# Four blocks of the second layer's memory keys, taken out of a scan and put behind it

## The chip, the cores and the metric

The kernel runs on one core of one Trainium2 chip. The metric is device time in microseconds (us), from one launch to its end. A core has a matrix engine (TensorE, "PE" in the profile; its weight loads are "PEld"), a vector engine (VectorE, "DVE"), a scalar engine (ScalarE, "ACT"), a general engine (GpSimd, "POOL") and a queue engine that starts the transfers of the weights (SyncE, "SP"). Each runs its own list of instructions in order, and they wait for each other at semaphores.

## The reference

Two blocks of two layers each, on 256 tokens of width 2048, all in float32. The first layer of the first block is a state space mixer (S5), cut here to what matters; its projections, its scan, its gate and its output projection are the stretch that the change touches. In the second block every layer attends to 256 memory rows through keys and values that depend on the inputs alone, so that the kernel can make them at any time before.

```python
def s5_mixer(x, w_in, ..., w_glu, b_glu, w_out):
    u, z = jnp.split(x @ w_in, 2, axis=-1)
    ...
    _, _, h_r, h_i = lax.associative_scan(_complex_linear_combine, (ar, ai, bu_r, bu_i), axis=0)
    y = einsum(c_re, h_r) - einsum(c_im, h_i) + d_skip * u
    g = jax.nn.gelu(y)
    y = g * jax.nn.sigmoid(g @ w_glu + b_glu)
    return (y * jax.nn.silu(z)) @ w_out

x = layer_norm(DEEPNORM_ALPHA * x + y, ln_g[layer], ln_b[layer])

def memory_cross_attention(h, m, w_q, w_kv, w_o, q_g, k_g):       # layer i, m = rms_norm(mem, g[i])
    kv = (m @ w_kv).reshape(b, nm, 2, N_X_HEADS, X_HEAD_DIM)
    k = rms_norm(kv[:, :, 0], k_g)                                # keys: the first 512 columns
    v = kv[:, :, 1]                                               # values: the last 512 columns
    ...
```

## The kernel before, in words

All weights come as blocks of 1 MB (128 x 2048 float32 in SBUF). SP fetches them in one fixed order into a ring of four slots. Every matrix product is done in split form: ACT casts a block to a high part `wH` (L1522, two instructions), DVE subtracts to get the low part `wL` (L2170, two instructions), and PE multiplies high by high, high by low and low by high. There are two slots for split weights, so ACT may cast block n+1 only when PE is done with block n-1. `one_block` on PE, on ACT and on DVE is one such step: PE multiplies block n, while ACT and DVE split block n+1. A group of blocks with one kind of result is a `Dense`: in style "feat" a chunk of two blocks fills one accumulator bank (matmuls at L1015, 48 for a block), in style "tok" a chunk fills two banks (L992, 24 for a block).

The start of the program runs thus. After the projection u, a scan over 16 pairs q = 0 to 15 (`s5_steps`). In each pair DVE does two steps: step A multiplies the inputs by cosine and sine (L2593 to L2599), step B runs four scans, rotates back and hands the states to PE (L2605 to L2615; after every second pair also `s5_sum`, L2578). For each pair POOL makes the phases (L815 to L822), ACT turns them into sine and cosine (`s5_trig`, L1753 to L1756), and PE makes inputs (L1238) and outputs (L1251). Before every second pair POOL also spreads the next small matrices (`widen`, L801 and L804), PE transposes them (`s5_turn`, L1226) and ACT copies them out (`s5_turned`, L1761).

Between these steps stand fillers, taken one by one from a list `items`: the blocks of the projection z (8), then for each layer l the transposes of the normalized memory (`turn_steps`, 4 steps; DVE L2143), its keys `kv_mem[l][0]` (4 blocks) and its values `kv_mem[l][1]` (4 blocks): 32 items, one ahead of the scan, one behind it, and 30 in it. The table `S5_FILL` says how many fillers come after each of the 32 steps (A of pair 0, B of pair 0, A of pair 1 and so on); PE, ACT and DVE all use it. The key for a chunk is copied out by ACT into `mem_kT`.

Behind the scan: GELU on ACT and its split (L1767, L1512, L2162), the gate `s5_glu` (4 blocks; sigmoid L1810, products L2629 and L2631, split again at L1512 and L2162), the output projection `s5_out` (8 blocks; DVE adds the residual at L2396 and takes statistics at L2401 in each of four chunks), then the layer norm (DVE L2033 to L2099, PE transposes L942, ACT L1494, DVE L2110) and the next projection `kv_cmp`.

Of the kernel before, what the change touches and what calls it, by code (L numbers as in the profile page):

```python
# [33 lines left out]
P = 128  # L34
# [3 lines left out]
FT = D // P  # L38
# [9 lines left out]
NH = 16  # L48
# [99 lines left out]
def program(nc, a, out):  # L148
    ctx = ExitStack()
    with ctx:  # L150
# [22 lines left out]
        geluH = hidL[:, 8:16, :]  # L173
        with ExitStack() as over:
# [202 lines left out]
        kv_mem = [(feat(a["w_xkv_2"][l], 0, XH, joined=False), tok(a["w_xkv_2"][l], 1, 1, 4)) for l in range(DEPTH)]  # L377
        glu_at = columns(a["a_w_glu"][0], 8, 2 * P)
        s5_glu = Dense(plan, lambda i, c, b: glu_at(c), 8, 2 * P, 1, 4, "feat")
        s5_out = tok(a["a_w_out"][0], 0, 4, 2, 2)  # L380
        kv_cmp = [feat(a["kv_w"], 4 * k, KVH) for k in range(2)]
# [139 lines left out]
        inputs_at = {id(s5_glu): (geluH, geluL), id(ab_out): (hidH, outL), id(c_out): (hidL, outL)}  # L521
# [20 lines left out]
        S5_FILL = [1] * 29 + [0, 1, 0]  # L542
# [53 lines left out]
        def into(H, L, first, n):  # L596
# [4 lines left out]
            (gT, 8, geluH, geluL, 0), (glT, 8, actH, actL, 0), (oT, NH, actH, actL, 0), (rgT, H8, hidH, outL, 0),  # L601
# [43 lines left out]
        def _(sp):  # L645
# [40 lines left out]
            for ph in (*kv_mem[0], *kv_mem[1], s5_glu, s5_out, *kv_cmp):  # L686
                stream(ph)
# [205 lines left out]
        def _(pe):  # L893
# [75 lines left out]
            def one_block(ph, i, c, b, turn_call=None, splits=(), hidden_before=None, late=None, tiles=None):  # L969
# [9 lines left out]
                if ph.style == "tok":  # L979
                    last_k = ph.blocks * ph.kt - 1  # L980
                    if i == 0 and c == 0 and splits:
                        pe.wait_ge(act_l, split_steps(splits[0]) + b + 1)
# [284 lines left out]
            def mem_turn(l):  # L1267

                if l == 1:
# [3 lines left out]
            items = join(block_steps(s5_z), *(join(mem_turn(l), block_steps(kv_mem[l][0], TURN_MEM[l]),  # L1273
                                                   block_steps(kv_mem[l][1])) for l in range(DEPTH)))
# [7 lines left out]
            next(items)  # L1282
            pe.wait_ge(act_l, split_steps(S_GELU + 1))
            dense(s5_glu)
            dense(s5_out, splits=[S_GLU])
            late = open_norm(TURN_LN1)
# [166 lines left out]
        def _(act):  # L1453
# [331 lines left out]
            def mem_keep(ph, dst):  # L1785

                if ph.style == "feat":
# [3 lines left out]

            items = join(
                block_steps(s5_z, lambda i, c, src: act.activation(
                    zT5[:, bass.ds(i * 4 + 2 * c, 2), :], src, ACT.Silu)),
                *(join(turn_steps(TURN_MEM[l], G_MEM + 16 * l), mem_keep(kv_mem[l][0], mem_kT[:, l]),
                       mem_keep(kv_mem[l][1], mem_v[:, l])) for l in range(DEPTH)))
# [7 lines left out]
            drain_chunk(act, kv_mem[1][1], 0, 0, mem_v_out(mem_v[:, 1]))  # L1804

# [12 lines left out]
            await_chunks(act, kv_mem[1][1])  # L1818
            split(S_GLU, glu_mixed)
            dense(s5_out)  # L1820
            root_of_mean_square(LN1, 1)
            norm_out(TURN_LN1, 0)


# [1108 lines left out]
```

## Time and profile before

| | |
|---|---|
| median of 3 runs | 3727.26 us (3722.67 to 3729.48) |
| profiled execution, span | 3725.2 us |
| PE busy | 3584.0 us (96%) |
| DVE busy | 2215.2 us (59%) |
| ACT busy | 1653.5 us (44%) |
| POOL busy | 234.2 us (6%) |
| scan: first A step of DVE to the last B step | about 92.4 to 321.5 us |

The profiled execution has no time of its own beside its span; it lies 2.1 us under the median of the runs. The busy shares are means over the whole program. In the scan the picture is another one, so the rows further down are taken from that stretch and from the 100 us behind it.

### The profile page before, as it was taken

Reading aid. Unit: us, or ns where it says so; the run is one execution under the profiler, and the core shown is the slowest. Engines: PE = TensorE matmul, PEld = TensorE weight load, DVE = VectorE, ACT = ScalarE, POOL = GpSimd, SP = SyncE. Lnnn points to the kernel's source line nnn. Section 1 sums busy time; section 2 is a strip of 40 time slices with the busy share of each in tenths; the row PEclk is TensorE's granted clock in tenths of the full one; section 3 lists DMA queues with packets and bytes.
Section 4 is the critical chain, followed back from the end, with each engine's and each line's share of the span. In section 5 each row is a group of like instructions: output and inputs, shape, how many; then the busy total and the mean of one; then the engine's idle time right before and its main releaser. Section 6 shows DMA issues by size and latency. Waiting matters only on the chain.

```text
span 3725.2 us, 47989 instructions
## 1 busy us (share of the span) xinstructions
PE 3584.0 (96%) x20133; PEld 3079.3 (83%) x20133; DVE 2215.2 (59%) x2908; ACT 1653.5 (44%) x2272; POOL 234.2 (6%) x236
## 2 busy tenths in 40 slices
PE   7888999999999999999999999999989999999999
PEld 6767788998987887888888888888877888888887
DVE  5997644555656655666555555555656655455554
ACT  4444434655645433454434434444433544344343
POOL 3562000000010020000000000000000000000000
PEclk9999999999999999999999999999999999999999
DMA  7334566555555664456656666566433566666664
GB/s 208 102 102 152 146 191 171 143 152 144 140 184 154 182 166 140 136 158 170 192 192 186 187 191 184 188 177 175 136 102 127 145 184 181 199 183 188 192 185 147
DMA packets 859479, 613.12 MB, mean 165 GB/s; under 512 B 10402, under 2 KB 752401, under 8 KB 858240
## 3 DMA queue, kind: packets, MB, share of 16 engines
q1 hardware_dynamic: 857168, 602.24, 55.3%
q0 software_dynamic: 2096, 7.81, 0.8%
q8 instruction: 159, 2.61, 0.3%
q14 instruction: 56, 0.46, 0.0%
HBM read 607.85 MB, written 2.16 MB: 164 GB/s over the span
## 4 chain that ended last, share of the span: by engine, by line
PE 83%; DVE 9%; ACT 3%; POOL 2%; issue 1%; SPq 0%; DMA 0%; DVEq 0%; ACTq 0%
PE acc L1003 27%; PE acc L992 26%; PE acc L1005 14%; PE acc L1015 10%; DVE wL L2170 3%; PE psC L1195 2%; PE psA L1164 1%; ACT wH L1522 1%; PE psA L1140 1%; DVE arena L2605 1%; PE psB L1178 1%; POOL arena L815 1%; DVE act L2143 0%; ACT arena L1494 0%; POOL mem_v L801 0%
## 5 line engine op out<-in xcount | busy, mean ns | idle before, releaser
L2170 DVE TENSOR_TENSOR wL<-ring,wH 128x1024 fp32r<-128x1024 f32 x1128 | 1346.6, 1235 | 976.5 <-ACT wH L1522 975.1
L1522 ACT CAST wH<-ring 128x1024 fp32r<-128x1024 f32 x1128 | 1126.5, 1047 | 1106.1 <-PE acc L1005 528.6
L1003 PE MATMUL acc<-act,wH 128*128 128x512 f32 x4480 | 1595.2, 400 | 8.9 <-DVE wL L2170 7.2
L1005 PE MATMUL acc<-act,wL 128*128 128x256 f32 x4480 | 1257.0, 281 | 0.0
L1003 PEld LDWEIGHTS acc<-act,wH 128*128 128x128 f32 x4480 | 843.7, 188 | 220.0 <-DVE wL L2170 9.0
L1005 PEld LDWEIGHTS acc<-act,wL 128*128 128x128 f32 x4480 | 848.3, 189 | 2.7 <-issue 1.9
L1015 PE MATMUL acc<-act,wH 128*128 128x256 f32 x2560 | 482.8, 290 | 14.7 <-DVE wL L2170 14.7
L1015 PEld LDWEIGHTS acc<-act,wH 128*128 128x128 f32 x2560 | 408.9, 195 | 19.6 <-DVE wL L2170 16.3
L992 PE MATMUL acc<-wH,act 128*128 128x512 f32 x1152 | 372.1, 399 | 8.8 <-DVE act L2162 7.7
L992 PE MATMUL acc<-wH,hidH 128*128 128x512 f32 x960 | 368.8, 393 | 6.9 <-DVE wL L2170 5.0
L1015 PE MATMUL acc<-act,wL 128*128 128x256 f32 x1280 | 366.5, 286 | 0.0
L992 PE MATMUL acc<-wL,hidH 128*128 128x512 f32 x896 | 349.3, 390 | 0.0
L992 PE MATMUL acc<-wH,hidL 128*128 128x512 f32 x832 | 325.6, 391 | 0.2
L992 PEld LDWEIGHTS acc<-wH,act 128*128 128x128 f32 x1152 | 219.2, 190 | 60.5 <-issue 11.7
L1015 PEld LDWEIGHTS acc<-act,wL 128*128 128x128 f32 x1280 | 250.1, 195 | 0.0
L992 PE MATMUL acc<-wL,act 128*128 128x512 f32 x576 | 226.5, 393 | 0.0
L992 PEld LDWEIGHTS acc<-wH,hidH 128*128 128x128 f32 x960 | 180.6, 188 | 49.8 <-DVE wL L2170 9.4
L992 PEld LDWEIGHTS acc<-wL,hidH 128*128 128x128 f32 x896 | 168.7, 188 | 34.1
L992 PEld LDWEIGHTS acc<-wH,hidL 128*128 128x128 f32 x832 | 156.7, 188 | 33.9 <-DVE wL L2170 1.1
L1693 ACT ACTIVATE score<-score,neg_max 128x256 f32<-128x256 f32 (+2 forms) x144 | 62.2, 433 | 171.4 <-DVE neg_max L2368 119.0
L992 PEld LDWEIGHTS acc<-wL,act 128*128 128x128 f32 x576 | 109.9, 191 | 23.9 <-issue 1.7
L581 DVE TENSOR_TENSOR arena<-arena,acc 128x512 f32<-128x512 f32 x52 | 35.8, 688 | 151.1 <-ACT arena L575 151.1
(357 smaller groups left out, 2734.1 us busy)
## 6 DMA issues: line engine op xcount, KB each, us to landing
ring<-in_w_ffn_in SPq DMA_DIRECT2D x176, 1024.0 KB, 5.8
ring<-in_w_ffn_out SPq DMA_DIRECT2D x88, 1024.0 KB, 5.1
ring<-in_b_w_in SPq DMA_DIRECT2D x64, 1024.0 KB, 6.3
ring<-in_w_in_ab SPq DMA_DIRECT2D x56, 1024.0 KB, 5.5
ring<-in_w_in_c SPq DMA_DIRECT2D x48, 1024.0 KB, 5.8
ring<-in_kv_w SPq DMA_DIRECT2D x24, 1024.0 KB, 5.7
ring<-in_a_w_in SPq DMA_DIRECT2D x16, 1024.0 KB, 7.4
ring<-in_w_xkv SPq DMA_DIRECT2D x16, 1024.0 KB, 5.2
```

Of the source, the lines that this page charges most:

```text
L815: chain.add(pool.tensor_scalar(cos[:, k, :], time_row, ssm[:, 3, 4 * i + j + k:4 * i + j + k + 1], None, ALU.mult))
L992: ins = pe.matmul(pair[:, m, :], x[:, k, rows], w[:, t, :], start=k == 0 and n == 0, stop=k == last_k and n == 2)
L1003: pe.matmul(bank.rearrange("p (h t) -> p h t", h=2), high[:, t, :], act2[:, t, :, :], start=t == 0, stop=False)
L1005: ins = pe.matmul(bank[:, T:2 * T], low[:, t, :], xH[:, t, :], start=False, stop=t == ph.kt - 1)
L1015: ins = pe.matmul(dst, w[:, t, f * P:(f + 1) * P], x[:, t, :], start=t == 0 and n == 0, stop=t == ph.kt - 1 and n == 2)
L1140: ins = pe.matmul(mean_bank(u)[:, j:j + 1], squares[j], mean_of[:, 0:1], start=True, stop=True)
L1164: ins = pe.matmul(psA[:, n % 2, at:at + K], u["q"][:, m * P:(m + 1) * P], u["k"][:, 0:K], start=True, stop=True)
L1178: ins = pe.transpose(psB[0:w, to:to + P], score[:, n % 2, at + kt * P:at + kt * P + w], ident[:, :])
L1195: ins = pe.matmul(psC[:, o * T + first:(o + 1) * T], u["v"](kt, o), probT[0:w, n % 2, kt * T:(kt + 1) * T - first], start=u["first"] and k ...
L1522: act.copy(wH[:, split_slot, cols], ring[:, slot, cols]).then_inc(h_made, 1)
L1693: act.activation(s, s, ACT.Exp, bias=neg_max[:, n % 2, m:m + 1], accum_out=denom[:, n % 2, m:m + 1]).then_inc(exp_ready, 1)
L2170: dve.tensor_tensor(wL[:, split_slot, cols], ring[:, slot, cols], wH[:, split_slot, cols].bitcast(F32), ALU.subtract).then_inc(l_made, 1)
```

## The change

The keys of the second layer, four blocks, are no longer fillers of the scan. They become three small groups `held`, each block a chunk of its own (`single`): two blocks between the scan and the gate, one between gate and output projection, one between output projection and layer norm. The scan keeps 28 items, 26 of them in it, and `S5_FILL` gets four more zeros: after step B of pairs 2, 5, 8 and 12. Since the keys need the transposed memory in `actH`, `actL` until then, the split of the gate's result goes to `hidH` instead. The values of the second layer are now the first to use the second transposed memory, and wait for all of it (`await_turn`). SP fetches the blocks in the new order. The number of blocks, matmuls, casts and low parts stays as it was; key copies on ACT are four of one tile instead of two of two tiles.

```diff
+        gluL, gluH = hidH[:, 0:8, :], hidH[:, 8:16, :]
...
-        kv_mem = [(feat(a["w_xkv_2"][l], 0, XH, joined=False), tok(a["w_xkv_2"][l], 1, 1, 4)) for l in range(DEPTH)]
+        def single(w, first, tiles):
+            at = columns(w, FT, P)
+            return Dense(plan, lambda i, c, b: at(first + c), FT, P, 1, tiles, "feat")
+        kv_mem = [(feat(a["w_xkv_2"][0], 0, XH, joined=False), tok(a["w_xkv_2"][0], 1, 1, 4)),
+                  (None, tok(a["w_xkv_2"][1], 1, 1, 4))]
+        held = [single(a["w_xkv_2"][1], 0, 2)]
         s5_glu = Dense(plan, lambda i, c, b: glu_at(c), 8, 2 * P, 1, 4, "feat")
+        held.append(single(a["w_xkv_2"][1], 2, 1))
         s5_out = tok(a["a_w_out"][0], 0, 4, 2, 2)
+        held.append(single(a["w_xkv_2"][1], 3, 1))
...
-        S5_FILL = [1] * 29 + [0, 1, 0]
+        S5_FILL = [1, 1, 1, 1, 1, 0] * 3 + [1] * 7 + [0, 1, 1, 1, 0, 1, 0]
...  (PE)
+            dense(held[0])
             pe.wait_ge(act_l, split_steps(S_GELU + 1))
             dense(s5_glu)
+            dense(held[1])
             dense(s5_out, splits=[S_GLU])
+            dense(held[2])
             late = open_norm(TURN_LN1)
...  (ACT)
             split(S_GELU, gelu_done)
             drain_chunk(act, kv_mem[1][1], 0, 0, mem_v_out(mem_v[:, 1]))
+            one_block(held[0], 0, 0, 0, None)
+            held_key(held[0], 0, 0)
+            one_block(held[0], 0, 1, 0, None)
+            held_key(held[0], 1, 1)
...
             dense(s5_glu, glu_gate)
-            await_chunks(act, kv_mem[1][1])
+            one_block(held[1], 0, 0, 0, None)
             split(S_GLU, glu_mixed)
+            held_key(held[1], 0, 2)
             dense(s5_out)
+            one_block(held[2], 0, 0, 0, None)
             root_of_mean_square(LN1, 1)
+            held_key(held[2], 0, 3)
...  (DVE)
             split(S_GELU)
+            split_weights_after(held[0], 0, 0, 0)
+            split_weights_after(held[0], 0, 1, 0)
...
+            split_weights_after(held[1], 0, 0, 0)
             dve.wait_ge(glu_mixed, 2)
             split(S_GLU)
             residual(s5_out, ALPHA)
+            split_weights_after(held[2], 0, 0, 0)
             layer_norm(LN1, 0, TURN_LN1)
```

What stands in DVE's row in the scan, from the end of step B of pair 2 to the filler of step A of pair 3. Before:

```order
L2615 TENSOR_TENSOR arena<-arena 128x512
L2170 TENSOR_TENSOR wL<-ring,wH 128x1024 x2
L2593 TENSOR_TENSOR arena<-psA,arena 128x512
L2594 TENSOR_TENSOR arena<-psA,arena 128x512
L2595 TENSOR_TENSOR arena<-psA,arena 128x512
L2596 TENSOR_TENSOR arena<-psA,arena 128x512
L2598 TENSOR_TENSOR arena<-arena 128x512
L2599 TENSOR_TENSOR arena<-arena 128x512
L2170 TENSOR_TENSOR wL<-ring,wH 128x1024 x2
```

And now, where the lines of DVE's code stand 29 further down (L2644 was L2615, L2199 was L2170):

```order
L2644 TENSOR_TENSOR arena<-arena 128x512
L2622 TENSOR_TENSOR arena<-psA,arena 128x512
L2623 TENSOR_TENSOR arena<-psA,arena 128x512
L2624 TENSOR_TENSOR arena<-psA,arena 128x512
L2625 TENSOR_TENSOR arena<-psA,arena 128x512
L2627 TENSOR_TENSOR arena<-arena 128x512
L2628 TENSOR_TENSOR arena<-arena 128x512
L2199 TENSOR_TENSOR wL<-ring,wH 128x1024 x2
```

The pair of low parts between the two pairs of the scan is gone, and step A of pair 3 follows step B of pair 2 at once; the same holds after pairs 5, 8 and 12.

DVE's row at the end of the output projection, from the low parts in its last chunk to the first rows of the layer norm (L2396 residual, L2033 to L2047 statistics, L2099 normalized rows). Before:

```order
L2170 TENSOR_TENSOR wL<-ring,wH 128x1024 x4
L2396 SCALAR_TENSOR_TENSOR xtok<-xtok,acc 128x2x512
L2401 BN_STATS stats<-xtok 128x6 x2
L2033 BN_AGGR moments<-stats 128x2 x2
L2038 COPY mean_sq<-moments 128x2
L2047 RECIPROCAL rstd<-root 128x2
L2099 TENSOR_SCALAR xtok<-xtok,moments,rstd 128x512 x8
```

And now:

```order
L2199 TENSOR_TENSOR wL<-ring,wH 128x1024 x4
L2425 SCALAR_TENSOR_TENSOR xtok<-xtok,acc 128x2x512
L2430 BN_STATS stats<-xtok 128x6 x2
L2199 TENSOR_TENSOR wL<-ring,wH 128x1024 x2
L2062 BN_AGGR moments<-stats 128x2 x2
L2067 COPY mean_sq<-moments 128x2
L2076 RECIPROCAL rstd<-root 128x2
L2128 TENSOR_SCALAR xtok<-xtok,moments,rstd 128x512 x8
```

Two low parts now stand between the residual's statistics and the layer norm.

## Rows read from the trace of the kernel before

**Rows 1.** The page: span, busy time of each engine with its share.
```profile
span 3725.2 us, 47989 instructions
PE 3584.0 (96%) x20133; PEld 3079.3 (83%) x20133; DVE 2215.2 (59%) x2908; ACT 1653.5 (44%) x2272; POOL 234.2 (6%) x236
```
**Rows 2.** Four pairs of the scan: stretch, length, busy PE, PEld, DVE, ACT, POOL, clock.
```profile
194.40:209.40 15.00, 15.00 (x106) 12.63 (x105) 14.80 (x19) 6.25 (x8) 8.43 (x6) 1.00 0.47 141
209.40:225.40 16.00, 14.35 (x71) 10.62 (x70) 15.48 (x20) 6.25 (x8) 13.02 (x10) 0.89 0.47 131
...
240.30:253.90 13.60, 8.31 (x43) 5.06 (x42) 13.35 (x23) 5.43 (x13) 9.42 (x9) 0.75 0.00 1
...
297.40:310.30 12.90, 12.90 (x69) 9.51 (x68) 12.80 (x19) 8.11 (x9) 6.26 (x5) 1.00 0.49 163
```
**Rows 3.** DVE's waits, 92.4 to 323.8 us: total, times, longest.
```profile
DVE arena L2593 <- ACT arena L1756: 3.3, 8, 1.0
```
**Rows 4.** Timeline of DVE in the scan: start, us, instructions, idle before.
```profile
198.61 3.45 DVE L2170 TENSOR_TENSOR wL<-ring,wH 128x1024 fp32r<-128x1024 f32 x2
...
213.11 3.89 DVE L2170 TENSOR_TENSOR wL<-ring,wH 128x1024 fp32r<-128x1024 f32 x2
...
222.62 2.36 DVE L2170 TENSOR_TENSOR wL<-ring,wH 128x1024 fp32r<-128x1024 f32 x2
225.47 0.69 DVE L2593 TENSOR_TENSOR arena<-psA,arena 128x512 f32<-128x512 f32 x1 [0.49 <-ACT arena L1756]
...
238.11 1.65 DVE L2143 SCALAR_TENSOR_TENSOR act<-acc,colsB,act 128x256 fp32r<-128x256 f32 x4
```
**Rows 5.** Timeline of POOL beside the filler at 213.11.
```profile
215.90 2.03 POOL L801 TENSOR_SCALAR mem_v<-score,state_half 128x128 f32<-128x128 f32 x1
...
219.32 0.73 POOL L804 TENSOR_SCALAR mem_v<-probT,group_half 128x128 f32<-128x128 f32 x1
```
**Rows 6.** Timelines of PE and ACT behind that.
```profile
220.10 0.92 PE L1226 MATMUL psB<-ident,mem_v 128*128 128x128 f32 x4 [1.65 <-POOL mem_v L804]
...
221.06 0.58 ACT L1761 COPY spare<-psB 128x512 f32<-128x512 f32 x1 [8.87 <-PE psB L1226]
...
223.44 0.63 ACT L1753 ACTIVATE arena<-arena 128x512 f32<-128x512 f32 x1
...
224.62 0.72 ACT L1756 ACTIVATE arena<-arena,consts 128x512 f32<-128x512 f32 x1
```
**Rows 7.** Matmuls of L1015 alone in one block: length, busy PE, PEld, clock.
```profile
59.90:66.05 6.15, 6.01 (x48) 5.81 (x48) 1.00 0.62 171
```
**Rows 8.** Timeline of PE: outputs of the last pair, then two waits behind the scan.
```profile
321.55 3.63 PE L1251 MATMUL psC<-arena,spare 128*32 128x256 f32 x16 [7.57 <-DVE arena L2615]
...
358.23 0.77 PE L992 MATMUL acc<-wH,act 128*128 128x512 f32 x1 [3.87 <-DVE act L2162]
...
409.51 1.97 PE L942 MATMUL psA<-ident,xtok 128*128 128x128 f32 x8 [4.92 <-DVE xtok L2099]
```
**Rows 9.** Timelines of ACT and DVE between gate and output projection.
```profile
354.40 0.98 ACT L1810 ACTIVATE arena<-acc,colsA 128x256 f32<-128x256 f32 x2 [2.89 <-PE acc L1015]
...
356.86 2.36 DVE L2162 TENSOR_TENSOR act<-arena,act 128x1024 fp32r<-128x1024 f32 x2
```
**Rows 10.** Busy time by stretch: first and second chunk of the output projection.
```profile
358.20:371.99 13.79, 13.76 (x49) 11.19 (x50) 6.08 (x6) 3.60 (x4) 3.75 (x5) 0.80 0.72 250
371.99:382.87 10.88, 10.88 (x49) 9.01 (x48) 7.13 (x8) 4.00 (x4) 0.00 (x0) 1.00 0.61 217
```
**Rows 11.** Timeline of DVE from the output projection's last chunk into the layer norm.
```profile
400.32 2.36 DVE L2170 TENSOR_TENSOR wL<-ring,wH 128x1024 fp32r<-128x1024 f32 x2 [1.77 <-ACT wH L1522]
...
405.88 1.29 DVE L2401 BATCH_NORM_STATS2 stats<-xtok 128x6 f32<-128x512 f32 x2
407.30 0.38 DVE L2033 BATCH_NORM_AGGREGATE moments<-stats 128x2 f32<-128x24 f32 x2
...
408.45 3.74 DVE L2099 TENSOR_SCALAR xtok<-xtok,moments,rstd 128x512 f32<-128x512 f32 x8
```

More of the change, by code:

```diff
@@ L520, in program @@
         cross_units = {id(layers[l][1]): xat[l] for l in range(DEPTH)}
-        inputs_at = {id(s5_glu): (geluH, geluL), id(ab_out): (hidH, outL), id(c_out): (hidL, outL)}
+        inputs_at = {id(s5_glu): (geluH, geluL), id(s5_out): (gluH, gluL), id(ab_out): (hidH, outL), id(c_out): (hidL, outL)}
         for _, xo_, parts_ in layers:
@@ L600, in program @@
         SPLITS = [(src, n, *into(H, L, first, n)) for src, n, H, L, first in (
-            (gT, 8, geluH, geluL, 0), (glT, 8, actH, actL, 0), (oT, NH, actH, actL, 0), (rgT, H8, hidH, outL, 0),
+            (gT, 8, geluH, geluL, 0), (glT, 8, gluH, gluL, 0), (oT, NH, actH, actL, 0), (rgT, H8, hidH, outL, 0),
             (nqT, H8, hidH, outL, H8), (dqT, NH, hidL, outL, 0))]
@@ L685, in _ @@
             stream(s5_z)
-            for ph in (*kv_mem[0], *kv_mem[1], s5_glu, s5_out, *kv_cmp):
+            for ph in (*kv_mem[0], kv_mem[1][1], held[0], s5_glu, held[1], s5_out, held[2], *kv_cmp):
                 stream(ph)
@@ L980, in one_block @@
                     last_k = ph.blocks * ph.kt - 1
+                    if turn_call is not None and b == 0:
+                        await_turn(pe, turn_call)
                     if i == 0 and c == 0 and splits:
@@ L1271, in mem_turn @@
                 yield from turn_steps(TURN_MEM[l], hs, RMS_MEM)
-            items = join(block_steps(s5_z), *(join(mem_turn(l), block_steps(kv_mem[l][0], TURN_MEM[l]),
-                                                   block_steps(kv_mem[l][1])) for l in range(DEPTH)))
+            items = join(block_steps(s5_z), mem_turn(0), block_steps(kv_mem[0][0], TURN_MEM[0]),
+                         block_steps(kv_mem[0][1]), mem_turn(1), block_steps(kv_mem[1][1], TURN_MEM[1]))
             pe.wait_ge(cols_copied, 3)
@@ L1790, in mem_keep, with held_key @@
                 return block_steps(ph, mem_v_out(dst) if ph is not kv_mem[-1][1] else None)
+            def held_key(ph, c, at):
+                drain_chunk(act, ph, 0, c, lambda i, c, src: act.activation(
+                    mem_kT[:, 1, at:at + 1, :], src[:, 0:1, :], ACT.Identity))
             items = join(
@@ L1794, in _ @@
                     zT5[:, bass.ds(i * 4 + 2 * c, 2), :], src, ACT.Silu)),
-                *(join(turn_steps(TURN_MEM[l], G_MEM + 16 * l), mem_keep(kv_mem[l][0], mem_kT[:, l]),
-                       mem_keep(kv_mem[l][1], mem_v[:, l])) for l in range(DEPTH)))
+                turn_steps(TURN_MEM[0], G_MEM), mem_keep(kv_mem[0][0], mem_kT[:, 0]),
+                mem_keep(kv_mem[0][1], mem_v[:, 0]), turn_steps(TURN_MEM[1], G_MEM + 16),
+                mem_keep(kv_mem[1][1], mem_v[:, 1]))
             s5_trig(0)
@@ L2616, in s5_steps @@
                     yield
-            items = join(block_steps(s5_z), *(join(turn_steps(TURN_MEM[l], G_MEM + 16 * l),
-                                                   *(block_steps(ph) for ph in kv_mem[l])) for l in range(DEPTH)))
+            items = join(block_steps(s5_z), turn_steps(TURN_MEM[0], G_MEM), *(block_steps(ph) for ph in kv_mem[0]),
+                         turn_steps(TURN_MEM[1], G_MEM + 16), block_steps(kv_mem[1][1]))
             next(items)
```

## The prediction

> **What bounds the kernel now.** I read the page first. PE is busy for 3584.0 of 3725.2 us, DVE for 2215.2 [rows 1]: over the whole program PE sets the time, and the change leaves PE the same matmuls. So it can only win or lose where PE is not the bound, and for that I went to the stretches. In the scan a pair with two weight blocks as fillers takes 15.0 us when odd and 16.0 us when even, and DVE is busy for 14.80 and 15.48 of them [rows 2]. Over the whole scan DVE waits 3.3 us in all, eight times, always for the sine and cosine of ACT [rows 3]. DVE is the bound there. PE is close behind (15.00 of 15.0 in the odd pair, 14.35 of 16.0 in the even one), and this is the number to distrust. Third, the timeline behind the scan, where PE is the bound, but with three holes: 7.57 us before the last pair's outputs, 3.87 us before the output projection, 4.92 us before the layer norm's transposes [rows 8]. The change pours blocks into the last two, and puts two more where there is no hole.
>
> **The scan, what goes.** Four blocks leave. Per block DVE loses two low parts. A filler behind step B costs 2.36 us, or 2.27 without its overlap with the next instruction (the row at 222.62 [rows 4]); a filler behind step A costs 3.45 in an odd pair and 3.89 in an even one (at 198.61 and 213.11), since POOL works beside it, and POOL's own L801 takes 2.03 us there [rows 5]. All four new zeros are behind step B, but the list moves up, and the eight transposes of the memory (1.65 us each on DVE, 1.57 net, at 238.11 [rows 4]) change places: by the table in the diff, behind A there were 12 blocks and 4 transposes and are now 10 and 6; behind B there were 10 and 4 and are now 8 and 2. The sum for DVE: two A blocks at 3.6 (the mean of 3.45 and 3.89, less 0.08 of overlap) make -7.2, two transposes more there +3.1, two B blocks -4.5, two transposes less -3.1: together -11.7 us. A check: the one pair that already has no filler behind B took 12.9 us, against 16.0 for an even pair with both, so 3.1 a filler [rows 2], which would make 12.4; POOL had no matrices to spread there, so I keep 11.7.
>
> The same rows allow a lower price. What the A filler loses to POOL (3.6 - 2.27 = 1.3 us) may not go with the block but fall on whatever DVE does then. Then four blocks are worth 4 x 2.27 = 9.1 us. The Trainium skill ("SBUF — State Buffer", section "Who interferes with whom") says that DVE operations with two SBUF inputs and GpSimd's reads take one shared port pair in turn, so that the second to start is blocked until the other is done. By that rule POOL's operations, which stay as many, go on blocking something, the price is 9.1, and the total below comes out 2.6 us later. The trace agrees that both sides stretch: L801 took 2.03 us beside a low part, L804 0.73 [rows 5]. I keep 11.7, because a pair filled with transposes, whose inputs are in PSUM, is the short one (13.6 us, at 240.30 [rows 2]), and 9.1 is the end of my range for this step.
>
> **The scan, what is late next.** Where the filler goes, step A of the next pair starts as soon as its sine and cosine are there. Behind an even pair this chain is long: POOL ends spreading at 219.32 + 0.73 = 220.05 [rows 5], PE transposes until 221.02, ACT copies, casts a block, and runs three activations from 223.44 to 225.34 [rows 6]; DVE began at 225.47, 0.49 late [rows 4]. Without the block ACT's cast drops out, and the three activations (1.9 us) follow the copy, which ends at 221.64: ready at about 223.5, while DVE would be free at 222.62 [rows 4]. So DVE waits some 0.9 us after pairs 2 and 8, which have such a chain; after pair 12, whose predecessors hold transposes, and after the odd pair 5, which has no spreading behind it, I count nothing. Cost +1.7. Scan: -11.7 + 1.7 = **-10.0 us**. PE gets room there: it does four blocks of 6.0 us less, so its blocks are not late even where it falls to the lower clock (0.75 and 0.89 in two of these pairs [rows 2]). The bounds: -14, if the waits for sine and cosine (3.3 us in all) go too, and -7, if the 9.1 are right and the chain holds all three even places by 0.7.
>
> **Two blocks before the gate.** PE has no hole for them. The hole of 7.57 us is ahead of the last outputs and stays, since DVE's last steps stand as before; then one block of values runs, as before, and hides GELU and its split; then the gate could start. The two blocks add their full length, 48 matmuls each in 6.01 us [rows 7]: **+12.0 us**. Their casts and low parts run beside PE's preceding block (2.36 us and ACT's 2 us beside 6.0), so nothing is added for them; if one came late it would cost under 1 us.
>
> **One block in the hole before the output projection.** The gate ends at 358.23 - 3.87 = 354.36 [rows 8]. ACT has its last sigmoids until 355.4, DVE its products until 356.8 and then the split until 359.2 [rows 9]. Now ACT casts the projection's first block and DVE makes its low parts ahead of the split: ACT's cast (1.8 us between copy and sine in [rows 6]) ends at about 357.3 and its two split parts some 2 us later; DVE makes low parts until 359.2 and the split from 359.2 to 361.5. The first half, which is all that the first block needs, is there at 360.4; PE ends the key block at 354.36 + 6.01 = 360.37. So the projection starts at about 360.5 instead of 358.23: +2.2. But today, behind the hole, its first chunk runs at a granted clock of 0.80 and takes 13.76 us, the second 10.88 at 1.00 [rows 10]. Without a hole I take the second's length for both: -2.9. Together **-0.6 us**; if the clock falls all the same, +2.2.
>
> **One block before the layer norm.** DVE's statistics end at 407.17; the norm starts at 407.30 [rows 11], and PE at 409.51, 2.2 us later. PE's projection ended at 409.51 - 4.92 = 404.59 [rows 8]. Now two low parts stand before the norm: their cast waits only for the projection's last block and is done before 407, so they cost 2.35 us on DVE (at 400.32 is such a pair [rows 11]). PE's transposes start at 409.51 + 2.35 = 411.9, and the key block ends at 404.59 + 6.01 = 410.6, inside. PE's hole shrinks to 1.3 us. If the clock stays up, the first transposes (1.97 us for eight [rows 8]) may be 0.5 shorter, from then on ACT's norm sets the pace as before. **+2.0 us**, between +1.0 and +3.0 if the key copy on ACT, which stands before the norm's output, holds that up too.
>
> **Sum.** -10.0 + 12.0 - 0.6 + 2.0 = +3.4 us. On the span of 3725.2 that is 3728.6; the runs' median lies 2.1 above the span, so 3730.7, say 3731. From the ends of each term: -14 + 12 - 0.6 + 1 = -1.6 and -7 + 13 + 2.2 + 3 = +11.2.
>
> **Rivals.** First, PE sets the scan's pace after all. For it: PE is busy in all of the 15.0 us of an odd pair, and DVE's waits for sine and cosine come from casts that wait for PE's blocks. Then a block taken out gives back 6.0 us, 24 in all, less the 1.7: the total is -22.3 + 13.4 = -8.9, so 3718. Against: DVE is busy in 14.80 of the same 15.0 us, and the pair with a single filler still took 12.9, not 9.
>
> Second, slower: the places that are emptied stay nearly as long, because step A waits for the chain POOL, PE, ACT that I priced at 0.9 twice. If at pairs 2, 8 and 12 the whole 2.9 per filler is lost to it, and PE, now idle, runs its small transposes and blocks at the lower clock, the scan gives 11.7 - 8.7 = 3.0 us, and the total is +10.4, so 3738. It decides from the point where the scan gives under 6 us, half of what I count. For it: DVE's every wait in the scan is for this chain [rows 3]. Against: ACT's cast of 2 us stands in the chain and goes with the filler.
>
> Third, the change doesn't do what it says: the blocks do not fill the holes, since their low parts stand in front of the very work that PE waits for. That is so for the layer norm and is in the sum; if it held for the output projection too, with the low clock, the total would be +6.2, 3733, still by my forecast's side.
>
> **Chances.** Measured on this kernel, 0.2% or 7.5 us is about what can be told from no change. The forecast and its neighbours (-1.6 to +7, the third rival inside) 0.73; PE as bound 0.11; the swallowed gain 0.16. That makes faster 0.11, same 0.73, slower 0.16. The range, 3719 to 3740, reaches from the first rival's edge to the upper end of the terms with the runs' own spread of some 3 us.
>
> **What will show it.** In the changed profile the scan should run 10 us shorter on DVE, with waits for L1756's successor of about a microsecond after pairs 2 and 8; PE's gate should follow two blocks without a hole; the wait of 3.87 us should be under half a microsecond, with the projection's first chunk as long as its second; the layer norm's transposes should wait about 1.3 us for DVE. I am wrong if the scan is shorter by over 17 us or by under 6, or if the projection still starts at the lower clock.

## The result, and the profile after

The changed kernel takes 3735.26 us (median of 15 runs, 3733.14 to 3739.36), the kernel before 3727.41 in the same session (15 runs, 3722.67 to 3730.59). The ratio is 1.0023, with a 95% interval of 1.0016 to 1.0031. It is 7.9 us slower, about the 0.2% that the prediction took for what can be told from no change; the interval holds 1.002 and not 1. The forecast of 3731 lies 4.3 us below, the range of 3719 to 3740 holds the time. But one term of the sum was wrong: the scan gave 2.9 us and not 10, and the prediction had called itself wrong for anything under 6. The rest of this text is mostly about that term.

The page of the changed kernel, its span and busy times, to stand beside [rows 1]:

```profile
span 3731.4 us, 47992 instructions
...
PE 3575.2 (96%) x20133; PEld 3070.5 (82%) x20133; DVE 2211.3 (59%) x2908; ACT 1655.0 (44%) x2274; POOL 228.3 (6%) x236
```

Every engine is as busy as before within 9 us, and the span grew by 6.2. So the loss is in waits, and the stretches must show where. Here is the kernel before by stretch: the scan (from the first A step to the last pair's A step) and what lies behind it (from the last pair's outputs to the second block of the projection `kv_cmp`); then the gate, whose 23.19 us are all PE. The columns are stretch, length, busy time of PE, PEld, DVE, ACT and POOL with counts, clock, DMA share and GB/s:

```profile
92.47:310.30 217.83, 193.72 (x1317) 158.20 (x1318) 212.42 (x293) 94.20 (x139) 133.72 (x94) 0.93 0.36 107
321.55:424.82 103.27, 91.96 (x489) 77.59 (x489) 65.83 (x82) 50.11 (x66) 3.75 (x5) 0.91 0.50 157
...
331.17:354.36 23.19, 23.19 (x193) 22.98 (x191) 13.51 (x14) 12.70 (x16) 0.00 (x0) 1.00 0.42 137
```

And the changed kernel: the same scan; pairs 6, 10 and 12 of it; behind it the same stretch; the gate with its three key blocks; the first two chunks of the output projection:

```profile
91.03:305.92 214.89, 171.63 (x1126) 136.06 (x1127) 199.64 (x285) 85.38 (x129) 128.10 (x94) 0.88 0.30 89
...
174.97:191.61 16.64, 9.99 (x50) 7.54 (x51) 14.76 (x22) 4.25 (x6) 14.87 (x13) 0.60 0.00 0
236.30:256.14 19.84, 16.74 (x93) 12.12 (x94) 15.46 (x20) 7.40 (x10) 16.69 (x13) 1.00 0.48 152
268.14:279.84 11.70, 9.35 (x47) 5.56 (x47) 10.90 (x20) 4.17 (x9) 8.72 (x9) 0.65 0.01 1
...
317.18:432.96 115.78, 110.12 (x680) 96.66 (x680) 74.91 (x90) 59.26 (x78) 4.00 (x5) 0.98 0.57 176
326.63:367.10 40.47, 40.47 (x337) 40.26 (x335) 22.91 (x23) 21.99 (x28) 0.00 (x0) 1.00 0.49 157
367.30:378.54 11.24, 11.17 (x49) 9.31 (x50) 6.21 (x6) 4.12 (x5) 4.00 (x5) 1.00 0.90 319
378.54:389.42 10.88, 10.88 (x49) 9.01 (x48) 7.13 (x8) 4.01 (x4) 0.00 (x0) 1.00 0.87 298
```

In the scan DVE works 12.78 us less (212.42 to 199.64), yet the scan is only 2.94 us shorter (217.83 to 214.89): DVE's idle time grew from 5.41 to 15.25. Pair 12, with nothing behind its step B, is as short as one would wish (11.70); pair 10 takes 19.84, and DVE works in only 15.46 of it. Before, pair 10 took 13.60, but then its fillers were transposes; an even pair with two blocks, as it has now, took 16.00 [rows 2]. Behind the scan the stretch is 12.51 us longer (103.27 to 115.78). The first A step is 1.44 earlier and the rest of the program 1.9 shorter, both in code that the change does not touch: -1.4 - 2.9 + 12.5 - 1.9 = +6.3, the span's 6.2 within rounding.

DVE's waits in the scan (total, times, longest), which answer to [rows 3]:

```profile
DVE arena L2622 <- ACT arena L1772: 9.1, 7, 4.3
DVE wL L2199 <- ACT wH L1538: 3.5, 3, 1.7
DVE arena L2607 <- PE psC L1264: 0.4, 1, 0.4
DVE act L2172 <- ACT act L1499: 0.3, 1, 0.3
```

There were 3.3 us of waits for sine and cosine, 0.3 for a transposed tile (a row that the prediction left out when it called all of DVE's waits waits for sine and cosine), and none for a high part. Now there are 9.1 for sine and cosine and 3.5 for high parts. PE's timeline behind the scan, to stand beside [rows 8] (start, length, instructions, idle before and who ended it; the first row lies in the scan and is read further down; then come the last pair's outputs, and the starts of the output projection, the layer norm's transposes and the second block of `kv_cmp`):

```profile
186.05 1.12 PE L1239 MATMUL psB<-ident,mem_v 128*128 128x128 f32 x4 [6.52 <-POOL mem_v L815]
...
317.18 3.63 PE L1264 MATMUL psC<-arena,spare 128*32 128x256 f32 x16 [7.85 <-DVE arena L2644]
...
367.37 0.47 PE L1005 MATMUL acc<-wH,hidH 128*128 128x512 f32 x1 [0.27 <-DVE hidH L2191]
...
418.10 1.09 PE L953 MATMUL psA<-ident,xtok 128*128 128x128 f32 x8 [1.22 <-DVE xtok L2128]
...
432.96 0.50 PE L1016 MATMUL acc<-act,wH 128*128 128x512 f32 x1 [1.83 <-DVE wL L2199]
```

The hole before the projection went from 3.87 to 0.27 us, the one before the transposes from 4.92 to 1.22. The hole of 7.57 before the last outputs is still there, at 7.85. DVE's timeline at the layer norm, beside [rows 11]:

```profile
412.43 1.29 DVE L2430 BATCH_NORM_STATS2 stats<-xtok 128x6 f32<-128x512 f32 x2
413.63 2.35 DVE L2199 TENSOR_TENSOR wL<-ring,wH 128x1024 fp32r<-128x1024 f32 x2
415.89 0.38 DVE L2062 BATCH_NORM_AGGREGATE moments<-stats 128x2 f32<-128x24 f32 x2
...
417.05 3.74 DVE L2128 TENSOR_SCALAR xtok<-xtok,moments,rstd 128x512 f32<-128x512 f32 x8
```

The two low parts stand exactly where the prediction put them, between statistics and norm, and cost their 2.35 us there.

### The profile page after: what moved, and what is told of

The parts are those of the page before. It is cut to its first block, busy times and chain, and to the rows that moved or that the text cites. A ratio compares the mean times of both kernels' runs of the same rounds, so it can differ in the third digit from the quotient of the medians.

```text
span 3731.4 us, 47992 instructions
## 1 busy us (share of the span) xinstructions
PE 3575.2 (96%) x20133; PEld 3070.5 (82%) x20133; DVE 2211.3 (59%) x2908; ACT 1655.0 (44%) x2274; POOL 228.3 (6%) x236
## 4 chain that ended last, share of the span: by engine, by line
PE 85%; DVE 9%; ACT 3%; POOL 2%; issue 1%; SPq 0%; DMA 0%; DVEq 0%; ACTq 0%
PE acc L1016 27%; PE acc L1005 26%; PE acc L1018 14%; PE acc L1028 10%; DVE wL L2199 3%; PE psC L1208 2%; PE psA L1177 1%; ACT wH L1538 1%; PE psA L1153 1%; PE psB L1191 1%; DVE arena L2634 1%; ACT arena L1510 0%; POOL arena L826 0%; DVE act L2172 0%; DMA ring<-in_a_w_in 0%
## 5 line engine op out<-in xcount | busy, mean ns | idle before, releaser
L2199 DVE TENSOR_TENSOR wL<-ring,wH 128x1024 fp32r<-128x1024 f32 x1128 | 1343.0, 1232 | 987.3 <-ACT wH L1538 985.7
L1028 PE MATMUL acc<-act,wH 128*128 128x256 f32 x2560 | 478.7, 289 | 11.7 <-DVE wL L2199 11.7
L1028 PEld LDWEIGHTS acc<-act,wH 128*128 128x128 f32 x2560 | 406.1, 194 | 16.4 <-DVE wL L2199 13.4
L1005 PE MATMUL acc<-wH,hidH 128*128 128x512 f32 x1088 | 408.7, 393 | 7.3 <-DVE wL L2199 5.0
L1005 PE MATMUL acc<-wL,hidH 128*128 128x512 f32 x960 | 374.6, 390 | 0.0
L1005 PE MATMUL acc<-wH,act 128*128 128x512 f32 x1024 | 332.1, 400 | 10.7 <-DVE act L2191 3.8
L1005 PEld LDWEIGHTS acc<-wH,hidH 128*128 128x128 f32 x1088 | 204.9, 188 | 55.0 <-DVE wL L2199 9.5
L1005 PEld LDWEIGHTS acc<-wH,act 128*128 128x128 f32 x1024 | 194.5, 190 | 57.9 <-issue 9.6
L1005 PEld LDWEIGHTS acc<-wL,hidH 128*128 128x128 f32 x960 | 180.9, 188 | 36.8
L1005 PE MATMUL acc<-wL,act 128*128 128x512 f32 x512 | 201.2, 393 | 0.0
L586 ACT COPY arena<-acc 128x512 f32<-128x512 f32 x52 | 30.5, 587 | 199.6 <-PE acc L1018 199.6
```

Source lines behind the costliest of these rows:

```text
L1005: ins = pe.matmul(pair[:, m, :], x[:, k, rows], w[:, t, :], start=k == 0 and n == 0, stop=k == last_k and n == 2)
L1028: ins = pe.matmul(dst, w[:, t, f * P:(f + 1) * P], x[:, t, :], start=t == 0 and n == 0, stop=t == ph.kt - 1 and n == 2)
L2199: dve.tensor_tensor(wL[:, split_slot, cols], ring[:, slot, cols], wH[:, split_slot, cols].bitcast(F32), ALU.subtract).then_inc(l_made, 1)
```

## Where the scan's gain went

The longest wait is at 256.14. ACT's timeline of the changed kernel ahead of it, in pair 10:

```profile
248.20 2.00 ACT L1538 CAST wH<-ring 128x1024 fp32r<-128x1024 f32 x2
253.19 1.02 ACT L1799 ACTIVATE mem_v<-acc 128x1024 f32<-128x1024 f32 x1 [3.00 <-PE acc L1005]
254.12 0.62 ACT L1769 ACTIVATE arena<-arena 128x512 f32<-128x512 f32 x1
...
255.29 0.72 ACT L1772 ACTIVATE arena<-arena,consts 128x512 f32<-128x512 f32 x1
```

and DVE's, in the same kernel:

```profile
249.50 2.35 DVE L2199 TENSOR_TENSOR wL<-ring,wH 128x1024 fp32r<-128x1024 f32 x2
256.14 0.69 DVE L2622 TENSOR_TENSOR arena<-psA,arena 128x512 f32<-128x512 f32 x1 [4.28 <-ACT arena L1772]
```

DVE is free at 251.86. It needs sine and cosine, whose three activations on ACT take 1.9 us and do not use the block that PE is multiplying. But on ACT the copy of the finished values (L1799) stands in front of them, and it waits 3.00 us for PE to finish the block. The kernel before has the same copy elsewhere; its ACT timeline in pair 9:

```profile
233.30 1.02 ACT L1783 ACTIVATE mem_v<-acc 128x1024 f32<-128x1024 f32 x1 [3.38 <-PE acc L992]
236.80 1.56 ACT L1483 ACTIVATE act<-acc,colsB 128x256 fp32r<-128x256 f32 x4 [2.48 <-PE acc L913]
238.24 0.64 ACT L1753 ACTIVATE arena<-arena 128x512 f32<-128x512 f32 x1
...
239.44 0.72 ACT L1756 ACTIVATE arena<-arena,consts 128x512 f32<-128x512 f32 x1
```

It waited 3.38 us for PE there too, but behind step A of its pair: the sine comes 4 us later, behind the filler of step B, so nobody noticed.

What moved it is the parity of the list. A block that ends a chunk makes ACT copy the chunk out. With blocks of z, keys and values in groups of two or four, each such block is an odd item of the list, and before, with one filler after every step from the first, odd items stood behind the steps A. One new zero shifts all that follows by one step, and they stand behind steps B, directly ahead of ACT's next sine and cosine; the next zero shifts them back. Between the zeros behind pairs 2 and 5, and between those behind pairs 8 and 12, the list is shifted, and two such blocks came to stand behind a step B there: the last one of z (item 7, pair 3, a wait of 1.22 us at 149.81) and the one of the first layer's values (item 19, pair 10, 4.28 us).

That is the theory of the copies, called D below. Its rivals (the chain among them is called C): PE was the scan's bound after all, or fell behind at its lower clock in the emptied pairs (the granted clock is 0.60 in pair 6, behind the emptied pair 5, and 0.65 in pair 12); or the emptied pairs themselves wait for the chain POOL, PE, ACT (the prediction's second rival).

## The experiments

Eight kernels ran, one of them twice, each beside the kernel before. "The scan" is from the first A step to the last pair's A step, as above: 217.83 us before, 214.89 after. The expectations count it to the last pair's outputs, some 11 us more. Most times are medians of 11 runs. The short names in brackets are those that the expectations use.

**The same blocks out, the copies back behind steps A (e1).** Only the table differs from the changed kernel: two zeros near each other early, so that the parity is kept, and the others at the end.

```diff
-        S5_FILL = [1, 1, 1, 1, 1, 0] * 3 + [1] * 7 + [0, 1, 1, 1, 0, 1, 0]
+        S5_FILL = [0 if k in (5, 7, 25, 27, 29, 31) else 1 for k in range(32)]
```

> The changed kernel with its six zeros of S5_FILL at steps 5, 7, 25, 27, 29, 31: the same 26 fillers in the scan, but every block whose end ACT has to copy out (last of a chunk of z, keys, values) stands behind a step A again, as in the kernel before. Theory D (drains): the scan gave 2.9 us instead of 10 because one zero shifts the list, so that these copies stand behind step B, straight ahead of ACT's sine and cosine for the next pair, and wait there for PE's block (waits of 4.3 and 1.2 us in DVE). Then the scan takes 219 to 222 us (226.0 in the changed kernel, 229.0 before) and the time is 3728 to 3731. Rival C (chain): the emptied places are swallowed by the chain POOL, PE, ACT whatever stands where; scan 225 to 227 us, time 3734 to 3736.

Measured: 3729.51 us against 3727.33, ratio 1.0003 (0.9994 to 1.0012). Its scan, by stretch:

```profile
90.70:301.43 210.73, 174.55 (x1120) 138.15 (x1121) 203.22 (x284) 85.46 (x129) 123.95 (x94) 0.86 0.30 90
```

and DVE's waits in it:

```profile
DVE arena L2622 <- ACT arena L1772: 4.6, 7, 1.1
DVE wL L2199 <- ACT wH L1538: 0.8, 1, 0.8
```

The scan is 4.16 us shorter than the changed kernel's, though DVE works 3.6 more in it: its idle time is 7.51 instead of 15.25. The longest wait for sine and cosine is 1.1 instead of 4.3. PE's clock in the scan (0.86) is no higher than in the changed kernel (0.88), so PE's speed does not explain the loss. But this table moves all zeros: its four blocks all come from behind step B, where the change takes two from behind step A and moves transposes. So alone it cannot price one copy.

**Only the copy of the first values moved (e2).** The table stays as in the change; on ACT the copy out of item 19 is taken out of its filler and put behind the next sine and cosine.

```diff
-                return block_steps(ph, mem_v_out(dst) if ph is not kv_mem[-1][1] else None)
+                return block_steps(ph)
+            def late_values():
+                drain_chunk(act, kv_mem[0][1], 0, 0, mem_v_out(mem_v[:, 0]))
...
-                mem_keep(kv_mem[0][1], mem_v[:, 0]), turn_steps(TURN_MEM[1], G_MEM + 16),
+                mem_keep(kv_mem[0][1], mem_v[:, 0]), late_values(), turn_steps(TURN_MEM[1], G_MEM + 16),
```

> The changed kernel with one copy moved on ACT: the values of the first layer are copied out behind the sine and cosine of pair 11 instead of ahead of them. D: the wait of 4.3 us at step A of pair 11 falls under 1 us, pair 10 takes about 16 us instead of 19.8, the time is 3731 to 3732. C: pair 10 keeps at least 18.5 us, since another link of the chain is as late; time 3734 to 3736.

Measured: 3732.13 us, ratio 1.0011 (1.0002 to 1.0020). ACT's timeline at the place:

```profile
247.99 1.99 ACT L1538 CAST wH<-ring 128x1024 fp32r<-128x1024 f32 x2
249.88 0.63 ACT L1769 ACTIVATE arena<-arena 128x512 f32<-128x512 f32 x1
...
251.07 0.73 ACT L1772 ACTIVATE arena<-arena,consts 128x512 f32<-128x512 f32 x1
```

and DVE's:

```profile
251.92 0.69 DVE L2628 TENSOR_TENSOR arena<-psA,arena 128x512 f32<-128x512 f32 x1 [0.27 <-ACT arena L1772]
```

The activations now follow the cast at once, DVE waits 0.27 us instead of 4.28, pair 10 takes 15.8 instead of 19.8, and the scan 210.87 instead of 214.89. One instruction of ACT, moved past three others, gives back 4.0 us of the trace and 3.1 of the median. This is the most direct of the runs: the table, the blocks and PE's clock in the scan (0.89) are as in the change, and the copy's place is shown to be the cause in pair 10. The time is just above the expected 3731 to 3732.

**The kernel before, with its table shifted and nothing taken out (e6).** If D holds, the shift must hurt without any block leaving.

```diff
-        S5_FILL = [1] * 29 + [0, 1, 0]
+        S5_FILL = [1] * 5 + [0] + [1] * 25 + [0]
```

> The kernel before with its 30 fillers, zeros at steps 5 and 31 instead of 29 and 31: no block leaves the scan, but all six later drains stand behind step B. D: DVE waits for sine and cosine grow from 3.3 to 8 or more, the scan takes 233 to 239 us, the time is 3731 to 3737. C: without an emptied place but one nothing happens: scan 228 to 230 us, time within 1.5 us of before.

Measured: 3735.87 us, ratio 1.0027 (1.0018 to 1.0036), as slow as the change itself. Its scan, by stretch:

```profile
92.48:323.49 231.01, 191.18 (x1300) 157.06 (x1300) 207.40 (x292) 93.08 (x139) 130.06 (x94) 0.90 0.32 96
```

DVE's waits there:

```profile
DVE arena L2593 <- ACT arena L1756: 21.5, 9, 6.0
```

and ACT's timeline at one of them, where a key copy stands ahead of the sine:

```profile
196.43 0.60 ACT L1788 ACTIVATE mem_kT<-acc 128x512 f32<-128x512 f32 x1 [5.06 <-PE acc L1015]
196.93 0.62 ACT L1753 ACTIVATE arena<-arena 128x512 f32<-128x512 f32 x1
...
198.10 0.72 ACT L1756 ACTIVATE arena<-arena,consts 128x512 f32<-128x512 f32 x1
```

The waits for sine and cosine go from 3.3 to 21.5 us and the scan from 217.83 to 231.01, further than expected: to the last pair's outputs it is 242.3 us, where 233 to 239 were expected. The 13.2 us of the scan are more than the median's 8.5: from the first A step to the first key mean (behind `kv_cmp`) the trace is 10.1 us longer (339.63 to 349.71), so some 3 us come back behind the scan.

**Only the two holes filled (e3).** Two key blocks stay in the scan, none goes ahead of the gate, one goes into each of the holes.

```diff
-                  (None, tok(a["w_xkv_2"][1], 1, 1, 4))]
-        held = [single(a["w_xkv_2"][1], 0, 2)]
+                  (feat(a["w_xkv_2"][1], 0, 2, joined=False), tok(a["w_xkv_2"][1], 1, 1, 4))]
+        held = [None]
...
-        S5_FILL = [1, 1, 1, 1, 1, 0] * 3 + [1] * 7 + [0, 1, 1, 1, 0, 1, 0]
+        S5_FILL = [0 if k in (25, 27, 29, 31) else 1 for k in range(32)]
...
-            dense(held[0])
```

> Only two of the four key blocks leave the scan, one for the hole ahead of the output projection and one for that ahead of the layer norm; none ahead of the gate. Zeros at steps 25, 27, 29, 31, so that all drains stand behind step A. D: two blocks are worth 5 to 7 us in the scan, the two holes cost 1 us more than they give: time 3721 to 3724, faster than before. C: the scan gives under 2 us; 3726 to 3729.

Measured: 3723.46 us, ratio 0.9990 (0.9981 to 0.9998). Its scan by stretch:

```profile
91.20:305.12 213.92, 183.74 (x1220) 148.30 (x1221) 207.94 (x289) 89.92 (x134) 129.83 (x94) 0.91 0.33 99
```

Two blocks out, 3.9 us less, where 5 to 7 were expected; four out gave 7.1 in the first experiment. Both tables take blocks from behind step B alone, for which the prediction's own price is 2.27 us each. So such a block, with the copies where they were, gives 1.8 to 2.0 us. By the changed kernel's trace the two in the holes cost 1.2 us together (further down: -0.4 and +1.6), less than they give; ahead of the gate a block costs 5.8, far more than it gives.

This run also tells the bound of the scan best: PE did 9.98 us less (193.72 to 183.74), DVE 4.48 less (212.42 to 207.94), and the scan became 3.91 shorter, so it followed DVE.

**The hole before the last outputs (e4).** The one block of values that ran behind the last outputs runs ahead of them, in the hole of 7.57 us that the change left as it was. The second edit stands on PE, ACT and DVE, behind the scan.

```diff
-        S5_FILL = [1, 1, 1, 1, 1, 0] * 3 + [1] * 7 + [0, 1, 1, 1, 0, 1, 0]
+        S5_FILL = [0 if k in (5, 7, 25, 27, 29) else 1 for k in range(32)]
...
-            next(items)
```

> e1 (drains behind step A) with one edit more: the last block of values stands ahead of the last pair's outputs, in PE's hole of 6 to 8 us there, and the first of the two key blocks ahead of the gate takes its place as the block that hides GELU. If the two blocks ahead of the gate cost their full length because PE has no hole behind the outputs, and the hole ahead of them is as idle as the profile says, this takes one block of 5.8 us out of PE's way, and the outputs run at the full clock (1.9 instead of 3.6 us): 3729.5 - 7 = 3722 to 3725. If DVE's last steps or the low parts hold the outputs anyway: 3728 or more.

Measured: 3725.10 us against 3727.44, ratio 0.9991 (0.9982 to 1.0000), just above the expected 3722 to 3725. The last outputs took 1.92 us instead of 3.63, PE having been at work before them; but with the block gone from behind the outputs, PE then waited 1.96 us for the low weights of the next block, and this piece of the gain was lost. Against the first experiment, from the first A step to the first key mean, the trace is 4.7 us shorter (344.27 to 339.57).

**One block in each hole, one ahead of the gate (e5).** One key block stays in the scan, and the block of values goes ahead of the last outputs, as in the experiment before.

```diff
-                  (None, tok(a["w_xkv_2"][1], 1, 1, 4))]
-        held = [single(a["w_xkv_2"][1], 0, 2)]
+                  (single(a["w_xkv_2"][1], 0, 1), tok(a["w_xkv_2"][1], 1, 1, 4))]
+        held = [single(a["w_xkv_2"][1], 1, 1)]
...
+        S5_FILL = [0 if k in (23, 25, 27, 29) else 1 for k in range(32)]
...
-            next(items)
```

> e3 (only the holes) with two edits: of the two key blocks still in the scan one hides GELU behind the outputs instead of the last block of values, and that one fills PE's hole ahead of the outputs. One block less in the scan than e3, none more behind the outputs. By the price that e1 and e3 show for a block in the scan (1.8 to 2 us) and 2 us for outputs at the full clock: 3723.5 - 4 = 3718 to 3721. If the hole is not to be had: 3721 to 3724.

Measured: 3719.87 us against 3727.44 (8 runs), ratio 0.9977 (0.9966 to 0.9987). The same kernel ran again, beside the last experiment of this section:

> e5 once more, beside e10 on one chip. e5 (3719.9) and e9 (3723.7) differ in time, but not in the trace up to the first key means (428.00 and 427.93 us). If the difference is between their edits, e5 comes out near 3720 again; if it is the spread of what follows, at 3721 to 3724.

Measured: 3722.13 against 3726.69, ratio 0.9986 (0.9977 to 0.9995). The two medians of one kernel differ by 2.3 us, on two chips. The wait behind the scan is here too; PE's timeline at the gate's start, first time:

```profile
324.61 0.35 PE L1028 MATMUL acc<-hidL,wH 128*128 128x256 f32 x1 [1.96 <-DVE wL L2197]
```

**The low parts inside the layer norm (e9).** From the kernel just shown, the two low parts ahead of the norm moved behind its first four normalized rows, to take their 2.35 us out of PE's way.

```diff
-            split_weights_after(held[2], 0, 0, 0)
-            layer_norm(LN1, 0, TURN_LN1)
+            layer_norm(LN1, 0, TURN_LN1, lambda: split_weights_after(held[2], 0, 0, 0))
```

> e5 with the two low parts that stand ahead of the layer norm on DVE moved into it, behind its first four normalized rows. If the 2.35 us of these low parts are what the block before the layer norm costs, PE's transposes start 1.2 us earlier, right behind the key block, and the time falls by 1 to 2 us against e5. If DVE's own chain of the norm sets the end, nothing: within 0.7 us of e5.

Measured: 3723.68, ratio 0.9991 (0.9983 to 1.0000). A miss, for neither of the two times expected came: PE's transposes began without a wait, at 405.09, but the first key mean behind the next projection began at 427.93 against 428.00. DVE has the same work to do in the norm either way; that its end sets what follows is read from the trace, not shown. The 3.8 us between this kernel and the first run of its parent do not lie in the stretch that the edit touches: they lie behind the first key mean, where the profile has 3293.6 us here and 3290.1 in the parent, but 3293.2 in the parent's second run.

**The gate's weights earlier (e10).** Again from the kernel with one block in each hole: ACT casts the key block ahead of GELU, and DVE makes its low parts ahead of GELU's split (the first rows are ACT's, those behind the dots DVE's).

```diff
+            one_block(held[0], 0, 0, 0, None)
             s5_gelu(1)
             split(S_GELU, gelu_done)
             drain_chunk(act, kv_mem[1][1], 0, 0, mem_v_out(mem_v[:, 1]))
-            one_block(held[0], 0, 0, 0, None)
...
+            split_weights_after(held[0], 0, 0, 0)
             split(S_GELU)
-            split_weights_after(held[0], 0, 0, 0)
```

> e5 with the gate's first weight block cast ahead of GELU on ACT, and its low parts ahead of GELU's split on DVE. In e5 PE waits 1.96 us for these low parts at 324.6 us and then runs at the lower clock. If that wait is what took back the hole's gain, the gate starts 2 us earlier and at the full clock, and the time is 2 to 3.5 us under that of e5 in the same call. If GELU's split becomes late instead: within 0.7 us of e5, or above.

Measured: 3719.39 us against 3726.69, ratio 0.9981 (0.9972 to 0.9990); 2.7 us under its parent on the same chip, and in the trace 4.5 us shorter from the first A step to the first key mean (337.69 to 333.19). PE's timeline, last matmuls of the key block and first of the gate:

```profile
323.69 0.28 PE L1028 MATMUL acc<-act,wL 128*128 128x256 f32 x1
323.81 0.28 PE L1028 MATMUL acc<-hidL,wH 128*128 128x256 f32 x1
```

The wait of 1.96 us is gone. This is the version to keep: 7.3 us under the kernel before, where the change is 7.9 above it. Its key blocks stand one in the scan, one ahead of the gate and one in each hole behind it, and its zeros stand at the table's end, where they put no copy ahead of a sine.

## Why the prediction was right, and where it was wrong

The time lies in the range, and no change beyond the noise was the likeliest outcome named, but part of that is luck. In the trace the stretches that the change touches grew by 9.6 us (-2.9 and +12.5), where +3.4 was forecast. The terms behind the scan hold; the scan's -10.0 came out at -2.9, outside its bounds of -14 to -7, and by the prediction's own sign ("by under 6") it was wrong there. The range was wide enough to hold that all the same.

**What bounds the scan: right.** DVE, not PE. In the change PE did 22 us less in the scan (193.72 to 171.63), DVE 12.78 less, and the scan followed neither, because of DVE's waits; where only two blocks left (e3) it followed DVE. The first rival, PE as the bound, is out: it wanted a scan 22 us shorter.

**The scan, what goes: right in size.** Predicted -11.7 of DVE's work, measured -12.78, and -12.44 (199.98) where the copy is moved and 4.0 us of the waits are gone. The price of 2.27 for a block behind step B holds by itself: the first experiment takes four such blocks and no other filler, which makes 9.1 and measured 9.20, and the kernel with only the holes takes two, 4.5 and 4.48. The price of a block behind step A, with POOL's share in it, has no run of its own; the lower total of 9.1 for the change, without that share, lies further off. But the shifted kernel before, with no block out, has 207.40, or 5.02 less: where DVE waits more, less of its work stands beside POOL's. So a part of the 12.78 may be the other face of the waits.

**The scan, what is late next: this is the step that failed.** It counted +1.7 us, for the sine and cosine behind the emptied pairs 2 and 8. DVE's idle time grew by 9.84. The two waits that it spoke of are there, at 133.63 and 221.41, and have about the size it gave (0.65 and 1.03, for some 0.9 each; 0.27 and 0.49 of them stood there before); a third, of 0.69 us behind pair 12, where it counted nothing, ends at 279.84. DVE's timeline of the changed kernel:

```profile
133.63 0.69 DVE L2622 TENSOR_TENSOR arena<-psA,arena 128x512 f32<-128x512 f32 x1 [0.65 <-ACT arena L1772]
...
149.81 0.69 DVE L2622 TENSOR_TENSOR arena<-psA,arena 128x512 f32<-128x512 f32 x1 [1.22 <-ACT arena L1772]
...
188.76 2.77 DVE L2199 TENSOR_TENSOR wL<-ring,wH 128x1024 fp32r<-128x1024 f32 x2 [1.71 <-ACT wH L1538]
...
221.41 0.69 DVE L2622 TENSOR_TENSOR arena<-psA,arena 128x512 f32<-128x512 f32 x1 [1.03 <-ACT arena L1772]
```

What it missed is in the pairs that kept their filler: above all 4.28 us behind pair 10, and 1.22 behind pair 3, where the shifted list put a copy ahead of the sine. The prediction followed the shift on DVE, block for transpose, and left ACT's copies out, though the table in the diff moves all three engines. The second experiment shows it for pair 10, the third that a shift alone does it. For pair 3 it is read from ACT's order and the same line waited for, and not shown: the kernel with only the holes, whose copy stands behind step A there, has a wait of 0.96 us at that place, behind a transpose.

A smaller part, 3.5 us of waits for high weights, was missed too. By the trace it starts with pair 5, emptied and followed at once by pair 6: POOL is still spreading for it, and PE waits 6.52 us for POOL (the row at 186.05 above). ACT's timeline of the changed kernel goes on from there:

```profile
187.20 0.59 ACT L1777 COPY arena<-psB 128x512 f32<-128x512 f32 x1 [15.16 <-PE psB L1239]
187.68 1.99 ACT L1538 CAST wH<-ring 128x1024 fp32r<-128x1024 f32 x2
...
195.07 2.00 ACT L1538 CAST wH<-ring 128x1024 fp32r<-128x1024 f32 x2 [3.59 <-PE acc L1028]
```

ACT copies the small matrices out before it casts, and DVE waits 1.71 us for that cast (the row at 188.76). PE's block behind it is late, and with it the slot into which ACT casts next; DVE's other two waits, 0.69 and 1.13, follow. The second experiment keeps the table, and the wait of 1.71 with it; the other tables have no wait for high weights above 0.8. So it goes with this table and not with the copy; that the chain above is the whole cause is read from the trace, not shown.

**Two blocks before the gate: right.** The gate's stretch holds three blocks more and is 40.47 - 23.19 = 17.28 us longer, all of it PE's: 5.76 for each, 11.5 for two; predicted 12.0.

**One block in the hole before the output projection: right.** The hole shrank by 3.60 us, the clock in the first chunk is 1.00 instead of 0.80 [rows 10], and the chunk takes 11.24 instead of 13.79. With 5.76 for the block that makes -0.4; predicted -0.6.

**One block before the layer norm: right.** The wait shrank to 1.22 (predicted 1.3). From the projection's end to the second `kv_cmp` block it was 424.82 - 404.59 = 20.23 us and is 432.96 - 411.14 = 21.82: +1.6; predicted +2.0.

**The rivals.** Together the terms behind the scan gave +12.5, predicted +13.4; the scan gave -2.9 instead of -10.0. That is the size of the second, slower rival (3.0), and its condition, under 6 us from the scan, was met, but its link carries only the smaller part. It had 2.9 us lost behind each of pairs 2, 8 and 12 to the chain POOL, PE, ACT; there the waits were 0.65, 1.03 and 0.69. The chain did bite behind pair 5, for which the prediction counted nothing, with the 3.5 us of waits for high weights. The larger part is the copies, one step beside the mechanism written down. The third rival is wrong: the low parts did not keep the blocks from their holes.

## What to carry to other kernels

Where one table deals out work to several in-order engines, a removed entry also moves every entry behind it; follow the shift on each engine, and look above all for an instruction that waits for a slow engine and comes to stand ahead of one that a fast chain needs. An engine that is busy 97% of a stretch gives back what is taken from it only as long as its inputs are early: price the next-latest input for every pair, also for those in which nothing is removed. Here blocks were cheap only in holes near their own length (-0.4 and +1.6 us, against 5.8 ahead of the gate), so move as many as there are holes and leave the rest.

## What the runs showed of the hardware that was not expected

DVE's busy time in one and the same list of work is no constant: with 30 fillers in the scan it was 212.42 us in one order and 207.40 in another, with the same instructions. By the trace it is POOL's work beside DVE's that counts: the low parts behind step A took 3.44 to 3.90 us before in all but the first pair, and 2.35 in some pairs of the shifted kernel, where POOL had nothing to do or its own two operations were the ones stretched (3.79 us instead of 1.84). A sum of busy times therefore does not price a removal by itself.

A short hole ahead of matmuls can cost more than its length, and does not always. With 3.87 us without work ahead of it the projection's first chunk ran at a granted clock of 0.80 in the mean, so partly at the lower of the two levels (1.2 and 2.4 GHz), and took 13.79 us [rows 10]; with 0.27 us ahead of it, at 1.00, 11.24. The last pair's outputs, 16 matmuls, took 3.63 us behind a wait of 7.85, but 1.92 behind one of 3.50 in the shifted kernel, and 1.92 where PE had run a block just before. And one and the same hole of 1.96 us was followed by 5.8 us at a granted clock of 1.00 in e4 and at 0.71 in both runs of e5. What makes the difference is not shown here.

Code that is the same in all kernels does not take the same time: the first A step came at 90.7 to 92.6 us, and the program from the first key mean on took 3289.9 to 3293.6 us in the profiles. One profile against another can therefore not tell 3 us; only the stretch that an edit touches, or the medians, can.
